# Five rounded weight places, three raw units, and a third special step in five input pairs

## What was changed

Rounded places go from 4 to 5 and raw units from 4 to 3, in the same memory. In the first five of the seven pairs steps 2, 3 and 5 are special; before, steps 2 and 5 were in the first pair and 3 and 5 in the other four. The sum of a unit's weights is made after the unit's own first piece; before, it was made after the first piece of the unit ahead of it. A third sum of activations (`sum_x(2)`) is made during the second v chunk, ahead of the pairs. The last pieces keep four end places.

```diff
-RING = 4
+RAW = 3
+RING = 5
+END = 4
...
-GROUPS_IN = (1, 4)
-SUM_AT_IN = [(2, 5)] + [(3, 5)] * 4 + [(2, 5)] * 2
-ORDER_IN = [(0, 2, 1, 3, 5, 4, 6, 7) if at[0] == 2 else (0, 2, 3, 1, 5, 4, 6, 7) for at in SUM_AT_IN]
+GROUPS_IN = (1, 4, 6)
+SUM_AT_IN = [(2, 3, 5)] * 5 + [(2, 5)] * 2
+ORDER_IN = [(0, 2, 1, 3, 5, 4, 6, 7) if len(at) == 2 else (0, 2, 1, 4, 3, 6, 5, 7) for at in SUM_AT_IN]
...
-        raw = place("raw", [P, RING, 2 * PIECE], f32, 0)
-        w_hi = place("w_hi", [P, RING, PIECE], f32r, 32)
-        w_lo = place("w_lo", [P, RING, PIECE], f32r, 48)
+        raw = place("raw", [P, RAW, 2 * PIECE], f32, 0)
+        w_hi = place("w_hi", [P, RING, PIECE], f32r, 24)
+        w_lo = place("w_lo", [P, RING, PIECE], f32r, 44)
...
-            sp.dma_start(raw[:, 3, :], stream[3]).then_inc(raw_landed[3], 16)
-            sp.dma_start(nat[:, 0, :], x_v[:, 0, :]).then_inc(x_ready[0], 16)
-            for u in range(RING, UNITS):
-                sp.wait_ge(w_rest, FIRST_PIECE[u - RING] + 2)
-                sp.dma_start(raw[:, u % RING, :], stream[u]).then_inc(raw_landed[u % RING], 16)
-                if u == RING:
+            for u in range(RAW, UNITS):
+                sp.wait_ge(w_rest, FIRST_PIECE[u - RAW] + 2)
+                sp.dma_start(raw[:, u % RAW, :], stream[u]).then_inc(raw_landed[u % RAW], 16)
+                if u == RAW:
+                    sp.dma_start(nat[:, 0, :], x_v[:, 0, :]).then_inc(x_ready[0], 16)
+                if u == RAW + 1:
                     sp.dma_start(nat[:, 1, :], x_v[:, 1, :]).then_inc(x_ready[1], 16)
...
-                    if u + 1 in SUM_UNITS and piece.n == FIRST_PIECE[u]:
-                        sum_weights(u + 1)
+                    if u in SUM_UNITS and piece.n == FIRST_PIECE[u]:
+                        sum_weights(u)
...
+                if i == 1 and j == 5:
+                    sum_x(2)
+                if i == 1 and j == 7:
+                    rest_of_x_sums(2)
```

More of the change, by code:

```diff
@@ L51 @@
 SUM_UNITS = _sum_units()
-SUMS_IN = 2 * PAIRS_IN
+SUMS_IN = sum(len(at) for at in SUM_AT_IN)
+SUMS_VO = sum(len(at) for at in SUM_AT_IN[:5])
 def _pieces():
@@ L76, in place_of @@
         return piece % RING
-    if piece >= PIECES - RING:
-        return piece % RING + RING_DEEP
+    if piece >= PIECES - END:
+        return piece - (PIECES - END) + RING_DEEP
     n = (piece - DEEP) % RING_DEEP
@@ L204, in build @@
         xs_lo = place("xs_lo", [P, 2, 4, P], f32r, 148.25)
+        xs_hi_3 = place("xs_hi_3", [P, 4, P], f32r, 176.25)
+        xs_lo_3 = place("xs_lo_3", [P, 4, P], f32r, 178.25)
+        xs_his = [xs_hi[:, 0], xs_hi[:, 1], xs_hi_3]
+        xs_los = [xs_lo[:, 0], xs_lo[:, 1], xs_lo_3]
         joined = place("joined", [P, 4, CW], f32, 152.25)
@@ L238, in build @@
         m_lo = place("m_lo", [P, KT, TOK], f32r, 128)
-        w_hi_end = place("w_hi_end", [P, RING, PIECE], f32r, 64)
-        w_lo_end = place("w_lo_end", [P, RING, PIECE], f32r, 80)
+        w_hi_end = place("w_hi_end", [P, END, PIECE], f32r, 64)
+        w_lo_end = place("w_lo_end", [P, END, PIECE], f32r, 80)
         w_hi_deep = place("w_hi_deep", [P, 2, PIECE], f32r, 144.25)
@@ L249, in build @@
         hi_places = [w_hi[:, i, :] for i in range(RING)] + [w_hi_deep[:, i, :] for i in range(2)]
-        hi_places += [w_hi_end[:, i, :] for i in range(RING)]
+        hi_places += [w_hi_end[:, i, :] for i in range(END)]
         lo_places = [w_lo[:, i, :] for i in range(RING)] + [w_lo_deep[:, i, :] for i in range(2)]
-        lo_places += [w_lo_end[:, i, :] for i in range(RING)]
+        lo_places += [w_lo_end[:, i, :] for i in range(END)]
         e_at = 180.25
@@ L341, in w_sums @@
         def w_sums(i):
-            if i < 2 * 5:
+            if i < SUMS_VO:
                 return w_sum_vo[:, i % 2, :]
@@ L359, in build @@
         early_x = sem("early_x")
-        raw_landed = [sem(f"raw_landed{i}") for i in range(RING)]
+        raw_landed = [sem(f"raw_landed{i}") for i in range(RAW)]
         w_rounded = sem("w_rounded")
@@ L492, in _ @@
             x_part(5)
-            sp.dma_start(raw[:, 3, :], stream[3]).then_inc(raw_landed[3], 16)
-            sp.dma_start(nat[:, 0, :], x_v[:, 0, :]).then_inc(x_ready[0], 16)
-            for u in range(RING, UNITS):
-                sp.wait_ge(w_rest, FIRST_PIECE[u - RING] + 2)
-                sp.dma_start(raw[:, u % RING, :], stream[u]).then_inc(raw_landed[u % RING], 16)
-                if u == RING:
+            for u in range(RAW, UNITS):
[4 more added lines that the diff above has]
+                if u == RAW + 1:
                     sp.dma_start(nat[:, 1, :], x_v[:, 1, :]).then_inc(x_ready[1], 16)
                     sp.dma_start(early[:, :], early_in).then_inc(early_ready, 16)
-                if u == RING + 4:
+                if u == RAW + 5:
                     sp.dma_start(cst[:, ident_cols.stop:], consts_in[:, ident_cols.stop:]).then_inc(cst_ready, 16)
@@ L830, in pair_in @@
                         i = at.index(step)
-                        sum_step(kt, whole, mixed, a_hi, a_lo, xs_hi[:, i], xs_lo[:, i], i + 1, i == 0, i == len(at) - 1)
+                        sum_step(kt, whole, mixed, a_hi, a_lo, xs_his[i], xs_los[i], i + 1, i == 0, i == len(at) - 1)
                     elif step == STEPS - 1:
@@ L1216, in split @@
                     elif piece.n == FIRST_PIECE[u]:
-                        act.wait_ge(raw_landed[u % RING], (u // RING + 1 if piece.reg is None else piece.cycle(2 * RING)) * 16)
-                    src = raw[:, u % RING, at:at + width]
+                        act.wait_ge(raw_landed[u % RAW], (u // RAW + 1) * 16)
+                    src = raw[:, u % RAW, at:at + width]
                     if summed:
@@ L1223, in split @@
                     deep = piece.reg is None and piece.n >= DEEP
-                    if not (deep and piece.n >= PIECES - RING):
+                    if not (deep and piece.n >= PIECES - END):
                         act.wait_ge(w_used, piece.at(RING + 1 - RING_DEEP if deep else 1))
@@ L1347, in round_x_sums @@
                 act.wait_ge(ms_summed, i + 1)
-                A(xs_hi[:, i, :, :], xs[:, :, :], ACT.Copy).then_inc(ms_rounded, 1)
+                A(xs_his[i][:, :, :], xs[:, :, :], ACT.Copy).then_inc(ms_rounded, 1)
             def k_slot(j, i):
@@ L1421, in _, with v_slot @@
             for i in range(2):
-                pieces(slot=(lambda j: (conv_slot(j), exp_slot(j))) if i == 0 else lambda j: exp_slot(8 + j))
+                def v_slot(j):
+                    if i == 0:
+                        conv_slot(j)
+                    elif j == 6:
+                        round_x_sums(2)
+                    exp_slot(8 * i + j)
+                pieces(slot=v_slot)
                 for t, b in enumerate(banks()):
@@ L1835, in sum_weights @@
                 i = SUM_UNITS.index(u)
-                dve.wait_ge(raw_landed[u % RING], (u // RING + 1) * 16)
-                b = raw[:, u % RING, :].rearrange("p (b c) -> p b c", b=4)
+                dve.wait_ge(raw_landed[u % RAW], (u // RAW + 1) * 16)
+                b = raw[:, u % RAW, :].rearrange("p (b c) -> p b c", b=4)
                 s = w_sums(i).rearrange("p (b c) -> p b c", b=4)
@@ L2065, in rest_of_x_sums @@
                 dve.wait_ge(ms_rounded, i + 1)
-                V.tensor_tensor(xs_lo[:, i, :, :], xs[:, :, :], xs_hi[:, i, :, :].bitcast(f32), SUB).then_inc(ms_rest, 1)
+                V.tensor_tensor(xs_los[i][:, :, :], xs[:, :, :], xs_his[i][:, :, :].bitcast(f32), SUB).then_inc(ms_rest, 1)
             def k_slot(j, i):
@@ L2144, in slot @@
                     def slot(j):
-                        if p == 0 and step == 3 and j == 0:
+                        if p == 0 and step == 4 and j == 0:
                             rope_k()
```

## The computation

```python
h = rms_norm(x, norm_g)
proj = jnp.einsum('bsd,dn->bsn', h, w_in)
(q_a, k_a, v_a, o_a, i_a, f_a, z_a, c_q, c_kv, k_r, z_b, g_a, g_b) = jnp.split(proj, offsets, axis=-1)
...
u = _rmsnorm(h, norm_mlp_g[layer])
a = jnp.square(jax.nn.relu(jnp.einsum('bsd,df->bsf', u, w_up[layer])))
h = h + jnp.einsum('bsf,fd->bsd', a, w_down[layer])
```

## Where the time went without the edit

| | |
|---|---|
| median of 3 runs | 2095.89 us (2095.5 to 2096.8) |
| profiled execution | 2096.05 us, span 2094.2 us |
| TensorE matmuls (PE) | 2080.3 us busy, 99%, x10024 |
| TensorE weight loads (PEld) | 1747.0 us, 83% |
| VectorE (DVE) | 1452.2 us, 69% |
| ScalarE (ACT) | 1120.6 us, 54% |
| chain that ended last | PE 96%, DVE 1%, ACT 1%, issue 1% |
| granted TensorE clock, mean | 0.999 |

### One profiled run, no edit

How to read it: one execution, slowest core, us unless ns; L and a number is a source line. 1 busy time by engine, 2 the same in 40 slices (tenths; PEclk the granted TensorE clock), 3 DMA queues, 4 the chain that set the end, 5 groups by cost and what they waited for, 6 DMA issues and landing times.

```text
span 2094.2 us, 25089 instructions
## 1 busy us (share of the span) xinstructions
PE 2080.3 (99%) x10024; PEld 1747.0 (83%) x10024; DVE 1452.2 (69%) x1893; ACT 1120.6 (54%) x1466; POOL 69.5 (3%) x85
## 2 busy tenths in 40 slices
PE   9999999999999999999999999999999999999998
PEld 7888888888888888888888888888888888888886
DVE  6877888875555786556554455566896896797794
ACT  6555555555444675554454454354564565465463
POOL 0000000000000020000000000000010000000000
PEclk9999999999999999999999999999999999999999
DMA  8555455564465544355755542455576477467564
GB/s 334 184 181 209 171 211 210 190 248 177 174 227 201 188 144 161 141 224 198 299 184 185 191 161 101 161 201 182 180 238 232 163 236 237 180 217 256 184 211 133
DMA packets 62196, 413.88 MB, mean 198 GB/s; under 512 B 7040, under 2 KB 7680, under 8 KB 14720
## 3 DMA queue, kind: packets, MB, share of 16 engines
q1 hardware_dynamic: 53856, 382.71, 50.8%
q0 software_dynamic: 7648, 28.84, 4.9%
q10 hardware_dynamic: 576, 0.73, 0.1%
HBM read 394.69 MB, written 8.39 MB: 192 GB/s over the span
## 4 chain that ended last, share of the span: by engine, by line
PE 96%; DVE 1%; ACT 1%; issue 1%; DMA 0%; SPq 0%; POOLq 0%; POOL 0%; DVEq 0%; ACTq 0%
PE proj L659 15%; PE proj L661 15%; PE proj L660 15%; PE proj L1118 11%; PE proj L1122 6%; PE proj L758 4%; PE proj L760 4%; PE proj L759 4%; PE tbank L758 2%; PE tbank L759 2%; PE tbank L760 2%; PE tbank L614 2%; PE bank_a L758 1%; PE bank_a L760 1%; PE bank_a L759 1%; PE bank_b L760 1%
## 5 line engine op out<-in xcount | busy, mean ns | idle before, releaser
L1827 DVE TENSOR_TENSOR w_lo<-raw,w_hi 128x1024 fp32r<-128x1024 f32 (+1 forms) x627 | 740.3, 1195 | 503.3 <-ACT w_hi L1227 496.4
L1227 ACT ACTIVATE w_hi<-raw 128x1024 fp32r<-128x1024 f32 (+1 forms) x627 | 641.9, 1035 | 705.9 <-PE proj L661 463.0
L659 PE MATMUL proj<-w_hi,a_both 128*128 128x512 f32 x1280 | 512.2, 400 | 1.0 <-DVE a_both L1914 0.9
L661 PE MATMUL proj<-w_hi,a_both 128*128 128x512 f32 x1280 | 499.9, 391 | 0.0
L660 PE MATMUL proj<-w_lo,a_both 128*128 128x512 f32 x1280 | 498.4, 389 | 0.0
L661 PEld LDWEIGHTS proj<-w_hi,a_both 128*128 128x128 f32 x1280 | 240.2, 188 | 51.7
L659 PEld LDWEIGHTS proj<-w_hi,a_both 128*128 128x128 f32 x1280 | 240.6, 188 | 48.6 <-DVE a_both L1914 1.8
L660 PEld LDWEIGHTS proj<-w_lo,a_both 128*128 128x128 f32 x1280 | 240.7, 188 | 47.5
L1118 PE MATMUL proj<-a_both,w_hi 128*128 128x512 f32 x672 | 160.7, 391 | 0.3 <-DVE a_both L1873 0.3
L1118 PEld LDWEIGHTS proj<-a_both,w_hi 128*128 128x128 f32 x672 | 123.5, 188 | 24.5 <-DVE a_both L1873 0.5
L1827 DVE TENSOR_TENSOR w_lo_deep<-raw,w_hi_deep 128x1024 fp32r<-128x1024 f32 x86 | 98.3, 1164 | 47.4 <-ACT w_hi_deep L1227 47.3
(11 more groups left out here) (530 smaller groups left out, 3086.3 us busy)
## 6 DMA issues: line engine op xcount, KB each, us to landing
raw<-stream SPq DMA_DIRECT2D x358, 1024.0 KB, 4.8
nat<-stg POOLq DMA_DIRECT2D x35, 256.0 KB, 8.5
nat<-x SPq DMA_DIRECT2D x2, 1024.0 KB, 16.6
z_store<-z POOLq DMA_DIRECT2D x1, 2048.0 KB, 8.3
ga_store<-z POOLq DMA_DIRECT2D x1, 2048.0 KB, 12.2
gb_store<-z POOLq DMA_DIRECT2D x4, 512.0 KB, 7.0
yb<-z_store POOLq DMA_DIRECT2D x4, 512.0 KB, 8.8
ga<-ga_store POOLq DMA_DIRECT2D x1, 2048.0 KB, 8.1
```

Of the source, the lines that this page charges most:

```text
L659: nc.tensor.matmul(banks[t][:, :], ah, wh, start=first, stop=False)
L661: last = nc.tensor.matmul(banks[t][:, :], al, wh, start=False, stop=end)
L1227: A(hi_places[s][:, 0:width], src, ACT.Copy).then_inc(w_rounded, 1)
L1827: V.tensor_tensor(lo_places[s][:, 0:width], src, hi_places[s][:, 0:width].bitcast(f32), SUB).then_inc(w_rest, 1)
```

## On the chip

New time over old: 1.0013, so close to no change.

The changed kernel takes 2098.74 us (2097.96 to 2099.91, 21 runs) against 2095.80 us before (2095.34 to 2097.02, 21 runs): ratio 1.0013, 95% interval 1.0007 to 1.0019. It is slower by 2.9 us, where 3.2 us faster had been forecast. The profiled executions have spans of 2094.2 us before and 2096.5 us after.

A forecast was written before the change was run, and what follows sets the result against it. TensorE was taken to set the pace in the pairs, 41.4 us against VectorE's 38.5 us per pair. Removing 15 matmuls saves 3.4 us, with waits about unchanged and start-up shifting some tenths: 2092.6 us, range 2090.0 to 2096.0.

The forecast's parts named there:

- TensorE sets the pace in the pairs, and 15 matmuls of 0.226 us are worth 3.4 us: Seven input pairs: TensorE needs 41.4 us per pair, VectorE 38.5 us; five more special steps save 3.4 us.
- About as much is lost to VectorE in the pairs as before: Pairs: TensorE's weight loads waited five times for VectorE, 2.3 us, about half lost; about as much after, in other places.
- Elsewhere the change should hardly matter: Outside the pairs: three raw units hardly matter, a unit landing in about 5 us and lasting 5.4 us; start-up shifts some tenths.
- The unfavourable case of the prediction: Pairs and MLP: VectorE about 1 us late in each of five pairs, MLP stalls from later sums; about 2098 us.

## Review

### Why the prediction was wrong

The main cause: once in each of the MLP's four slabs TensorE waits 1.17 us for banks of the up projection. VectorE makes the rest part of the weights piece by piece, in a fixed order, as many pieces ahead of TensorE as there are rounded places, and in the MLP these are now seven, before six. The seventh piece of an MLP pair is the first of its second special step's unit. Since the sum of a unit's weights now follows the unit's own first piece, three operations (2.6 us) stand on VectorE ahead of the add that reads these banks. TensorE starts 0.09 us after the add ends. With the slower first matmul behind each wait (0.31 us to the next start, where 0.23 us is usual) the four waits cost 5.0 us, where the kernel before lost nothing. With the old order of the sums put back in the MLP alone the kernel took 2093.22 us, 5.5 us less than the changed kernel's 2098.74 us; with the new order kept and VectorE running six pieces ahead instead it took 2094.30 us.

Step by step:

- *TensorE sets the pace in the pairs, and 15 matmuls of 0.226 us are worth 3.4 us.* Right: with two special steps per pair and everything else of the change, the pairs ran without any wait in 294.4 us from the first product's start to the last's, 1299 intervals of 0.2267 us.
- *About as much is lost to VectorE in the pairs as before.* The size was off. VectorE's five waits of 2.3 us in all were put at about half lost; by the intervals between starts 1.5 us were lost before and 2.4 us after. A special step takes the 7.0 us of VectorE that were counted against 4.75 us of TensorE, and the second of two in a row arrives late in each of the five pairs: 2.0 of the 2.4 us are lost there. Without the third special step the rest of the change leaves no wait there at all, so that step gives 0.7 us of its 3.4 us.
- *Elsewhere the change should hardly matter.* This is the step that failed; it put the MLP at nothing, and the MLP became 5.2 us longer. It was argued from three raw units alone, and these cost TensorE nothing there: with three raw units and the old order the MLP takes 552.8 us, to the tenth what it took before. What was not followed is that one more rounded place, and the sum's new position, shift VectorE's program against the operations that free banks.

The unfavourable case of the prediction did name stalls in the MLP from sums that come later, together with about 1 us lost in each of the five pairs, at about 2098 us. That this is near the measured 2098.74 us is in good part luck: in the pairs only 0.9 us more than before was lost in all, and in the MLP TensorE waited for no sum, but for an add that stood behind one. The measured time also lies within 0.2% of the time before, which was given a chance of 0.67, but on the other side of it: a saving was expected, and what came is a smaller saving less a loss that was not.

The account: -3.4 us for the matmuls, +0.9 us of waits in the pairs (2.4 - 1.5), +5.0 us in the MLP, together +2.5 us; measured are +2.9 us by the medians and +2.3 us by the spans. By stretches of the two traces: -0.4 us up to the pairs, -2.4 us in them, -0.3 us from there to the MLP's first pair, +5.2 us to its last, +0.2 us behind it. The few tenths outside the pairs and the MLP were not pinned down; the start of the pairs alone differs by 1.2 us between the traces of the changed kernel's variants (151.4 to 152.6 us).

The Trainium skill, "PSUM — Partial Sum Buffer", section "Engine vs sequencer instructions", says that VectorE's queue is strictly first in, first out. The trace agrees: the add stood behind the sum's operations until 1492.57 us, though ScalarE's copy for it had ended at 1488.51 us.

### What to carry to other kernels

More look-ahead moves work forward in the program of an in-order engine, and so ahead of whatever that engine owes to others at a stage's end. After such a change list, at each border between stages, what stands ahead of the operation that frees a bank or buffer, and how much slack it had: here the add had 1.5 us to spare behind the seventh piece alone, and 2.6 us of new work were put ahead of it. A gain that must pass an engine busy 47 of 50 us is to be priced with its local bursts, not with its mean: VectorE had time enough over a whole pair, and yet 2.4 us of 3.4 us went.

### What was not expected

With the changed places neither order of the weight sums is good everywhere: the new one costs 5.2 us in the MLP (558.0 against 552.8 us), the old one 5.8 us in the pairs (299.5 against 293.7 us), by the same mechanism. The kernel with the new order in the pairs and the old one in the MLP has the lowest median measured, 2093.22 us, 2.6 us below the kernel before. And a wait for a semaphore that VectorE raised late was put down to "issue" in the profile, not to VectorE; only the end of the add, 0.09 us ahead of the matmul, gave it away.
